# A mixer-and-experts layer on one core: the conv input is projected third, from rows without the shift, and the shift is added behind the projection

## The edit

The order of the transfers becomes ada 0, ada 1 (now the two scale blocks), h, ada 2, ada 3 (now the shift blocks), q, and so on. x is scaled as soon as the scale vector is there (`scaledT`), h is projected from that, and the shift joins `hT` later. What the shift adds to the conv input is one row, shift @ w_h: it is made by eight matmuls of the broadcast shift vector, copied, turned into a column `h_shift`, and added as the bias of ScalarE's copy of h. Both row tiles of x are turned before ada 1, and TensorE turns the identity 44 times at the start and 8 times more before ada 1. The names of the semaphores and of the tile `h_shift` [128 x 4] are left out below.

```diff
@@ -23,6 +23,8 @@
 SLOTS = 32
 RING = 7
 SMALL_AT = 6
+WARM = 44
+WARM_MORE = 8
 
 
 def hybrid_retention_moe_layer(nc, x, c, positions, ada_w, ada_b, norm_mix_g, norm_ffn_g, w_in, conv_w, conv_b,
...
@@ -62,11 +64,17 @@
 
 
 
-    units = [("ada", u) for u in range(4)]
     column_sets = ("q", "k", "v", "g", "b", "c", "h")
-    used = ("q", "k", "h", "c", "b", "v", "g")
-    for i, name in enumerate(used):
-        units += [("win", column_sets.index(name))] + ([("ada", 4 + i)] if i < 6 else [])
+    used = ("h", "q", "k", "c", "b", "v", "g")
+    ada_block = (2, 3, 0, 1) + tuple(range(4, 12))
+    vector_of = (1, 1, 0, 0) + tuple(u // 2 for u in range(4, 12))
+
+    def win_unit(name):
+        return "win", column_sets.index(name)
+
+    units = [("ada", 0), ("ada", 1), win_unit("h"), ("ada", 2), ("ada", 3), win_unit("q"), ("ada", 4),
+             win_unit("k"), ("ada", 5), win_unit("c"), ("ada", 6), win_unit("b"), ("ada", 7), ("ada", 8),
+             win_unit("v"), ("ada", 9), win_unit("g")]
     win_turn = {name: i + 1 for i, name in enumerate(used)}
     units += [("wout", 0), ("wout", 1), ("ada", 10), ("ada", 11)]
     BY_DVE = range(4, 12)
...
@@ -140,12 +148,14 @@
 
 
         decay = front([H, S])
+        scaledT = decay.rearrange("p a c -> p (a c)").rearrange("p (j s) -> p j s", j=KD)
         kT = front([CT4, S])
         tmp_c, tmp_s = front([RW]), front([RW])
         assert taken[0] == KD * F
 
         b_sb = front([CT4, S])
         v_sb = front([TT, RW])
+        shift_part = v_sb[:, 0, :]
         u_pad = front([CT4, S + KC - 1])
         trig = front([2, TT, HALF])
         trig_arg = front([4, 2, TT, HALF])
...
@@ -332,6 +349,9 @@
 
             return y_ret[:, k, :] if k < CT4 else qT[:, k - CT4, :]
 
+        def pair_bank(u):
+            return 6 if u == 2 else 0
+
         def unit_used(n):
 
             kind, u = units[n]
...
@@ -372,8 +392,9 @@
                 if n >= RING:
                     sp.wait_ge(*unit_used(n - RING))
                 rows = {"ada": ada_rows, "win": win_rows, "wout": wout_rows}[kind]
+                block_of = ada_block[u] if kind == "ada" else u
                 sp.dma_start(ring[n % RING][:, :].rearrange("p (j f) -> p j f", j=KD),
-                             rows[:, :, u * U:(u + 1) * U]).then_inc(ring_full[n % RING], 16)
+                             rows[:, :, block_of * U:(block_of + 1) * U]).then_inc(ring_full[n % RING], 16)
 
             def load_gate(k, ex):
                 sp.dma_start(gate_slot[k], expert_view(gate_rows, ex)).then_inc(gate_full[k], 16)
...
@@ -520,7 +541,6 @@
                 return last
 
             pe.wait_ge(consts, 1)
-            pe.wait_ge(c_ready, 1)
 
             def ada(u, dst=ps_part):
                 w = unit(("ada", u))
...
@@ -544,14 +564,14 @@
                     pe.wait_ge(fold_read, u)
                 both = part[:, :, :].rearrange("p a c -> p (a c)")
                 for j in range(KD):
-                    last = nc.tensor.transpose(banks(0, 2)[:, j * P:(j + 1) * P], both[:, j::KD], ident[:, :])
+                    last = nc.tensor.transpose(banks(pair_bank(u), 2)[:, j * P:(j + 1) * P], both[:, j::KD], ident[:, :])
                 last.then_inc(fold_done, 2)
 
             def win_tokens(name, dst, between=None):
                 w = unit(("win", column_sets.index(name)))
                 for t in range(TT):
                     for j in range(KD):
-                        if name == used[0] and t == 0:
+                        if name == "q" and t == 0:
                             wait_hT(0, j)
                         last = mm(dst[:, t * U:(t + 1) * U], hT[:, j, t * P:(t + 1) * P], w[:, j, :],
                                   start=(j == 0), stop=(j == KD - 1))
...
@@ -607,40 +627,74 @@
                               src[:, 2 * i:2 * i + 2, :].rearrange("p m s -> p (m s)"), start=True, stop=True)
                 last.then_inc(done, 1)
 
+            def scaled_block(m, rows):
+                w = unit(("win", column_sets.index("h")))
+                for j in rows:
+                    if m == 0:
+                        pe.wait_ge(scaled_act if j % 4 < 2 else scaled_dve, j // 4 * 2 + 2)
+                    mm(ps_yT[:, m * S:(m + 1) * S], w[:, j, m * P:(m + 1) * P], scaledT[:, j, :],
+                       start=(j == 0), stop=(j == KD - 1))
+
+            for i in range(WARM):
+                nc.tensor.transpose(banks(0, 1)[:, 0:P], ident[:, :], ident[:, :])
+            pe.wait_ge(c_ready, 1)
             ada(0, partials(0))
             turn_x(0, TT, banks(2, 4))
+            turn_x(1, TT, banks(2, 4)).then_inc(xT_done, 1)
+            for i in range(WARM_MORE):
+                nc.tensor.transpose(banks(0, 1)[:, 0:P], ident[:, :], ident[:, :])
             ada(1, partials(1))
-            turn_x(1, TT, banks(2, 4)).then_inc(xT_done, 1)
             fold_pair(0)
+            pe.wait_ge(fold_read, 2)
+            scaled_block(0, range(KD))
+            scaled_block(1, range(KD))
             ada(2, partials(2))
+            scaled_block(2, range(KD // 2))
             ada(3, partials(3))
+            scaled_block(2, range(KD // 2, KD))
             fold_pair(2)
-            win_tokens("q", ps_p)
+            scaled_block(3, range(KD))
+            pe.wait_ge(shift_wide, 1)
+            w = unit(("win", column_sets.index("h")))
+            for j in range(KD):
+                q = j % 4
+                last = mm(banks(7, 1)[32 * q:32 * q + 32, :], c_wide[:, j, :], w[:, j, :],
+                          start=(j < 4), stop=(j >= 4))
+            last.then_inc(win_done, 1)
+
+            def turn_shift():
+                pe.wait_ge(shift_part_read, 1)
+                for m in range(CT4):
+                    last = nc.tensor.transpose(ps_s[:, m * P:(m + 1) * P], shift_part[:, m * P:(m + 1) * P],
+                                               ident[:, :])
+                last.then_inc(shift_turned, 1)
+
+            win_tokens("q", ps_p, between=turn_shift)
+            pe.wait_ge(h_shift_ready, 1)
             pe.wait_ge(rows_in, 16 * 4)
             nc.tensor.transpose(ps_s[:, 0:(KC + 3) * CT4], small_rows,
                                 ident[0:(KC + 3) * CT4, 0:(KC + 3) * CT4]).then_inc(smallT_done, 1)
             win_tokens("k", ps_q)
+            pe.wait_ge(h_read, 1)
             fold_unit(4)
+            pe.wait_ge(smallT_read, 1)
             pe.wait_ge(q_ready, 2 * TT)
-            win_channels("h", ps_p)
+            turn(q_rot, qT_done)
+            win_channels("c", ps_p)
+            pe.wait_ge(qT_ready, 1)
+            pe.wait_ge(k_ready, 2 * TT)
+            turn(k_rot, kT_done)
             fold_unit(5)
-            pe.wait_ge(smallT_read, 1)
-            turn(q_rot, qT_done)
-            pe.wait_ge(k_ready, 2 * TT)
-            win_channels("c", ps_q)
-            pe.wait_ge(qT_ready, 1)
-            turn(k_rot, kT_done)
-            pe.wait_ge(h_read, 1)
-            win_channels("b", ps_p)
+            win_channels("b", ps_q)
             fold_pair(6)
             pe.wait_ge(kT_ready, 1)
             scores(0)
             scores(1)
-            pe.wait_ge(u_ready, 1)
+            pe.wait_ge(b_ready, 1)
             win_tokens("v", ps_q, between=lambda: (scores(2), scores(3)))
             scores(4)
             scores(5)
-            pe.wait_ge(b_ready, 1)
+            pe.wait_ge(u_ready, 1)
             channel_block("g", ps_p, 0)
             scores(6)
             scores(7)
...
@@ -921,10 +975,15 @@
                     act.wait_ge(fold_done, u - 1)
                 nc.scalar.copy(part[:, u % 2, :], src).then_inc(part_read, 1)
 
-            def hT_by_act(src):
+            def scaled_by_act(src):
                 for j in (0, 1, 4, 5):
-                    nc.scalar.activation(hT[:, j, :], src[:, j * S:(j + 1) * S], ACT.Identity,
-                                         scale=scale_a[:, 0, j:j + 1], bias=modcol[:, 0, j:j + 1]).then_inc(hT_act, 1)
+                    nc.scalar.activation(scaledT[:, j, :], src[:, j * S:(j + 1) * S], ACT.Copy,
+                                         scale=scale_a[:, 0, j:j + 1]).then_inc(scaled_act, 1)
+
+            def hT_by_act():
+                for j in (0, 1, 4, 5):
+                    nc.scalar.activation(hT[:, j, :], scaledT[:, j, :], ACT.Identity,
+                                         bias=modcol[:, 0, j:j + 1]).then_inc(hT_act, 1)
 
             def channels(ap):
                 return ap.rearrange("p (m s) -> p m s", m=CT4)
...
@@ -932,25 +991,37 @@
             def tokens(ap):
                 return ap.rearrange("p (t n) -> p t n", t=TT)
 
-            for u in range(4):
-                part_copy(u, partials(u))
+            part_copy(0, partials(0))
+            part_copy(1, partials(1))
             act.wait_ge(xT_done, 1)
             act.wait_ge(scales_ready, 1)
-            hT_by_act(banks(2, 4))
+            scaled_by_act(banks(2, 4))
             act.wait_ge(trig_arg_ready, 1)
```

(62 more changed lines are left out.)

## The program it belongs to

```python
mod = silu(c) @ ada_w + ada_b                      # (1, 6144), six vectors
shift_m, scale_m, gate_m, shift_f, scale_f, gate_f = split(mod, 6)
h = rms_norm(x, norm_mix_g) * (1 + scale_m) + shift_m
q, k, v, g, b_gate, c_gate, h_conv = split(h @ w_in, 7)   # 512 columns each
y_ret  = silu(g) * group_norm(retention(rotary(q), rotary(k), v)) * beta_ret
u      = c_gate * h_conv
y_conv = group_rms(b_gate * (causal_conv3(u, conv_w) + conv_b)) * beta_conv
x = x + gate_m * (concat(y_ret, y_conv) @ w_out)
h = rms_norm(x, norm_ffn_g) * (1 + scale_f) + shift_f
x = x + gate_f * experts(h)      # top-1 of 4 groups, top-2 of its 8 experts, 32 experts in all
out = rms_norm(x, norm_final_g)
```

## Baseline

| what | before |
|---|---|
| median of 3 runs | 635.05 us (634.8 to 635.82) |
| the profiled execution | 636.05 us, its span 634.3 us |
| TensorE busy | 424.3 us, 67% of the span |
| VectorE / ScalarE busy | 199.5 us / 62.1 us |
| moved by DMA | 247.91 MB, mean 391 GB/s |
| DMA rate in 20 to 30 us / in 60 to 70 us | 387 / 387 GB/s |
| chain of waits that ended last | TensorE 57%, DMA 33%, SyncE's queue 4%, VectorE 4% |

### Its profile

One profiled execution on the slowest core, in us unless ns is written; L12 is line 12 of the kernel. 1 busy time (PEld: TensorE's weight loads), 2 busy tenths in 40 slices (PEclk: granted clock), 3 DMA queues, 4 the chain that ended last, 5 costly groups with the idle time before them and its releaser, 6 DMA issues.

```text
span 634.3 us, 6366 instructions
## 1 busy us (share of the span) xinstructions
PE 424.3 (67%) x2613; PEld 206.0 (32%) x2613; DVE 199.5 (31%) x336; ACT 62.1 (10%) x123; POOL 10.3 (2%) x54
## 2 busy tenths in 40 slices
PE   1689999999999862970495079209813960695384
PEld 0234788576465420420141024003401420241021
DVE  1056647779981610320041022103200410030203
ACT  3131010122131100000010001000100100010102
POOL 3020000000000000000000000000000000000000
PEclk9979999999998995996699579758975995698888
DMA  9999997959599999999999999999999999999993
GB/s 303 388 324 386 386 387 290 329 214 428 208 362 377 428 430 430 423 431 428 430 429 428 429 428 430 429 429 425 428 428 429 426 429 429 430 428 427 422 403 149
DMA packets 42608, 247.91 MB, mean 391 GB/s; under 512 B 5700, under 2 KB 5724, under 8 KB 29791
## 3 DMA queue, kind: packets, MB, share of 16 engines
q1 hardware_dynamic: 42590, 247.68, 95.8%
HBM read 246.63 MB, written 1.05 MB: 390 GB/s over the span
## 4 chain that ended last, share of the span: by engine, by line
PE 57%; DMA 33%; SPq 4%; DVE 4%; issue 1%; ACT 1%; DVEq 0%; ACTq 0%
DMA ring<-in_expert_w_gate 28%; PE ps L753 18%; PE ps L568 9%; PE ps L789 8%; PE ps L556 7%; PE ps L741 5%; PE ps L667 4%; DMA ring<-in_ada_w 4%; SPq L451 3%; DMA ring<-in_expert_w_down 2%; DVE arena L1343 1%; PE ps L775 1%; DVE arena L1399 1%; PE ps L539 1%; PE ps L547 1%
## 5 line engine op out<-in xcount | busy, mean ns | idle before, releaser
L753 PE MATMUL ps<-ring,arena 128*32 128x512 f32 x736 | 122.1, 650 | 155.6 <-DMA ring<-in_expert_w_gate 143.7
L753 PEld LDWEIGHTS ps<-ring,arena 128*32 128x32 f32 x736 | 34.0, 119 | 242.1 <-issue 240.5
L1384 DVE TENSOR_SCALAR arena<-arena 128x512 f32<-128x512 f32 x8 | 3.4, 426 | 233.2 <-ACT arena L1003 233.2
L753 PE MATMUL ps<-arena 128*32 128x512 f32 x224 | 64.8, 743 | 0.0
L789 PE MATMUL ps<-late_gate,arena 128*32 128x512 f32 x256 | 56.9, 594 | 11.0 <-DVE arena L1399 10.3
L789 PE MATMUL ps<-ring,arena 128*32 128x512 f32 x256 | 56.8, 594 | 0.0
L568 PE MATMUL ps<-late_gate,ring 128*128 128x256 f32 x256 | 56.7, 380 | 0.0
L568 PEld LDWEIGHTS ps<-late_gate,ring 128*128 128x128 f32 x256 | 48.2, 190 | 7.6 <-issue 1.1
L556 PE MATMUL ps<-ring,late_gate 128*128 128x512 f32 x96 | 43.8, 614 | 2.0 <-ACT late_gate L926 2.0
L747 PE MATMUL ps<-arena 128*128 128x512 f32 x64 | 29.6, 603 | 11.9 <-DVE arena L1395 10.1
L1083 DVE SCALAR_TENSOR_TENSOR part<-ring,cvec,part 128x512 f32<-128x512 f32 x48 | 36.1, 752 | 1.6
(11 more groups left out here) (211 smaller groups left out, 338.4 us busy)
## 6 DMA issues: line engine op xcount, KB each, us to landing
ring<-in_expert_w_up SPq DMA_DIRECT2D x32, 2048.0 KB, 26.4
ring<-in_expert_w_gate SPq DMA_DIRECT2D x16, 2048.0 KB, 14.4
arena<-in_expert_w_gate SPq DMA_DIRECT2D x16, 2048.0 KB, 18.9
ring<-in_expert_w_down SPq DMA_DIRECT2D x14, 2048.0 KB, 12.0
late_gate<-in_expert_w_down SPq DMA_DIRECT2D x14, 2048.0 KB, 34.0
ring<-in_ada_w SPq DMA_DIRECT2D x12, 2048.0 KB, 17.1
ring<-in_w_in SPq DMA_DIRECT2D x7, 2048.0 KB, 17.6
ring<-in_w_out SPq DMA_DIRECT2D x2, 2048.0 KB, 10.0
```

The lines of the kernel that those rows point to most:

```text
L753: last = mm(dst[SLOTS * k:SLOTS * (k + 1), :], xgT[:, j, SLOTS * k:SLOTS * (k + 1)], w[k][:, j, :], start=(j == 0), stop=(j == KD - 1))
```

## Timing with the edit

Faster: a run takes 0.5% less time than it did.

| | before | changed |
|---|---|---|
| median of 20 runs each | 636.12 us (634.38 to 638.83) | 632.65 us (629.56 to 636.15) |
| ratio, 95% interval | 1 | 0.995 (0.9935 to 0.9965) |
| first profiled execution | 636.05 us, span 634.3 us | 636.15 us, span 634.3 us |
| second profiled execution of the changed kernel | | 629.64 us, span 627.9 us |

The change is a gain of 0.5%, about 3.5 us, where 8 us were forecast. The changed kernel was profiled twice and took 636.15 and 629.64 us, close to the two ends of its range, so both profiles are compared with the kernel before by their stages, and not by the end alone. In the changed kernel h is third in the queue of transfers but the first matrix that TensorE projects; before, q and k came ahead of it.

What follows compares the result with a forecast made beforehand. TensorE sets the pace where the change acts, transfers set the end only in the expert stage. q 6 us later but 13.8 us of h gone gives net 8 us; clock effects left it at 8: 627 us, range 623 to 632.5.

Steps and rivals of the forecast that it cites:

- q's slow part: q ran at the lower clock for part of its time, 15.53 against 13.93 us for k; warming turns may save that 1.6 us.
- The forecast start of 43 us: Start of q on TensorE, 6 us later than before, with the 13.8 us of h gone behind it: net 8 us.
- busy without a gap from the fourth ada block on: Where the change acts, TensorE sets the pace and does not wait after the fourth ada block.
- Where the work before q was placed: Queue at 5.4 us per matrix: ada 1 18.5, h 23.9, shift blocks 29.3 and 34.7; h's blocks fill 24 to 42 us.
- The clock: The new h blocks may run into the lower clock and cost up to 7 us, partly hidden in the wait for ada 3.
- The rival that was named: h all at half clock, conv input holding up k and c, q 13 us later: about 637 us; no chance given.
- The warming: The identity turns on TensorE ahead of q may save the 1.6 us that q lost at the lower clock.
- Passed on behind q: VectorE's added work lies in idle time, the ring's releases move with TensorE; 8 us less transfer idle brings the end 8 us forward.

## Looking back

### Why the prediction had the direction right and the size wrong

The changed kernel was profiled twice, at 636.15 us and at 629.64 us. All times below are starts of work on TensorE, in us from the start of the span; "ada 1" is the second ada block, in the changed kernel the second scale block, and before, h was projected behind q and k:

| profile | ada 1 | first h block | q | output projection | first expert round | span |
|---|---|---|---|---|---|---|
| before | 18.49 | 67.54 | 37.05 | 151.51 | 208.94 | 634.3 |
| changed, first profile | 21.18 | 28.45 | 51.29 | 150.78 | 208.21 | 634.3 |
| changed, second profile | 20.55 | 26.22 | 47.12 | 146.61 | 202.40 | 627.9 |
| changed, no identity turns | 21.60 | 27.27 | 48.63 | 148.12 | 203.92 | 629.7 |
| changed, more identity turns | 21.05 | 28.42 | 49.31 | 148.80 | 204.60 | 629.8 |
| before, 44 turns in front | 18.66 | 69.05 | 38.50 | 153.02 | 210.44 | 635.6 |

**The main cause.** The kernel gained because TensorE does h's matmuls (13.81 us before) in the time in which it had waited for the shift blocks: from q to the output projection it needs 99.49 us now and needed 114.46 us. The difference of 14.97 us is h (13.81) and q's slow part (1.60), less the turn of the shift row (0.44). So every start of q ahead of 37.05 + 14.97 = 52.02 us is a gain at the output projection: 0.73 us at 51.29 us, 4.90 us at 47.12 us. The forecast start of 43 us would have been 9 us on this scale. The forecast took 8: it counted h alone and left q's slow part open. Those 1.60 us were saved in all four changed profiles, with and without the turns, since q (7.07 and 6.87 us in its two halves) now runs behind the low stretch of the clock. Before, TensorE was not busy without a gap from the fourth ada block on, as the forecast said: it waited twice more, 0.69 and 1.96 us, and only then reached q at 37.05 us. The gain was small because q started at 47.12 to 51.29 us and not at 43 us.

**Where the work before q was placed: the step that failed.** The forecast had ada 1 at 18.5 us, h from 24 us and q near 43 us. In the second profile, with the full clock up to q, q starts 4.1 us later than that, in two pieces, about 2.2 us of landing and 1.9 us of TensorE's own work.

- Landing: ada 1 started at 20.55 us, 2.05 us late, and the path from there to h took 5.67 us, which puts h at 24.2 us if it had started at 18.5 us. The forecast carried the landing times of the old queue over by counting transfers of 5.4 us. In four profiles with the new queue ada 1 started on its landing at 20.55 to 21.60 us, in two with the old at 18.49 and 18.66 us. The trace records sixteen shares of a transfer. The eighth of the second transfer landed at 17.5 us before and at 17.5 and 17.8 us in the two executions of the changed kernel, but the last at 18.4 us before and at 21.1 and 20.5 us after. Two shares trail the rest: fourteen had landed by 18.9 and 18.5 us, the other two at 20.5 and 21.1 us and at 20.4 and 20.5 us. The transfers were slower just then: over 14 to 20 us they ran at 360 to 373 GB/s with the new queue and at 390 and 389 GB/s with the old. The lag went down the queue, so the two shift blocks landed at 32.1 and 38.3 us in the first profile and at 31.3 and 36.7 us in the second, where 29.3 and 34.7 us had been forecast. The Trainium skill ("DMA: Bandwidth & Descriptors", "Why a DMA increments its semaphore by 16 and not by 1") says that the engines of a transfer finish independently and that only the full count of 16 means that all has landed. By that a wait ends with the slowest share, and so it is here: in the first profile the last share landed at 21.13 us and ada 1 started at 21.18 us.
- Size of TensorE's own work: from the first h matmul to q it took 20.90 us in the second profile, and 19 us had been left for it. The forecast had h and the two shift blocks fill 24 to 42 us, 18 us; they took 18.15 us (14.45 for the four h blocks, 1.85 for each shift block). To that it added 1 us each for the fold and the shift matmuls, which gives 44 us and not the 43 us that it took. The fold took 0.89 us, the eight shift matmuls 1.85 us. So 1 us is a slip in the sum and 0.85 us the shift matmuls, put too small.

**The clock: named as a risk, its size too wide, its cost real.** The forecast said that the low stretch could fall on the h blocks and cost up to 7 us. It did in the first profile: 9.09 against 7.14 us for blocks 0 and 1, 2.76 against 1.97 us for ada 1, 1.99 against 1.18 us for the fold, 3.55 us in all. The wait for ada 3, the second shift block, hides little of it: in both profiles the block had landed before TensorE came to it, but only just. Without the 3.55 us TensorE would have come to it at 37.8 us in the first profile, 0.5 us ahead of its landing at 38.3 us, so I estimate the net cost at 3 us. The changed kernel without the turns, at the full clock, did wait for this block, 0.40 us. In the second profile no stretch of the first 225 us was at the lower level. So the gain is 0 us in one profile and 6 us in the other, and the median of 3.5 us lies between; how often the low stretch falls on h was not counted over the other executions.

**The rival that was named.** The forecast's other outcome was about 637 us, with q 13 us later than before, all of h at half clock and the conv input holding up k and c. The first profile looks like it, q 14.24 us later and 636.15 us, but for other reasons: only h blocks 0 and 1 met the low stretch, the rest was landing and TensorE's own work, and k and c were not held up, since from q to the end of b's projection both profiles take 59.56 us without a gap.

**The warming.** The forecast gave it at most 1.6 us. Without it the changed kernel took 0.9923 (0.9895 to 0.9951) of the time before, and put into the kernel before alone it gave 0.9999 (0.998 to 1.0018). It bought nothing that can be measured.

**Passed on behind q: right.** VectorE, the ring and the transfers took nothing back. Over all six profiles the first expert round follows the output projection by the same distance but for the gather (57.42 or 57.43 us with the slow gather, 55.79 or 55.80 us with the fast one), and the span follows the first expert round: in the four changed profiles, in the order of the table, 0.7, 6.5, 5.0 and 4.3 us ahead of before there became 0, 6.4, 4.6 and 4.5 us at the end. The transfers' idle time from 95 us on fell from 20 to 12 us in the second profile. What had not been foreseen is a low stretch of the clock further on: the gather's sixteen matmuls took 3.84 us in the three profiles whose output projection began before 149 us, and 5.46 or 5.47 us in the other three. It adds 1.6 us to the gain there. Three against three does not show that the earlier start is the reason.

**What stays open.** Why two shares of the second transfer trail by 2 to 3 us with the new queue was not tried. Candidates are the other column blocks (2 and 3 in place of 0 and 1) and the h matrix behind them; the turns of the identity are ruled out, since without them the last share came at 21.6 us. The loading of instructions is no candidate for it: in three of the four profiles no 16 KB packet of the instruction queue ran between the start and 29 us. That the lag goes with the queue rests on four profiles against two. With the 44 turns in front of the kernel before the third transfer came 1.5 us late (25.43 against 23.92 us); there one share alone trailed, and a 16 KB packet of the instruction queue had run from 22.3 us for 1.1 us, where before the first such packet ran at 40.3 us. Nor was it tried whether less work ahead of q, for instance the shift matmuls placed behind q, would give back their 1.85 us.

### What to carry to other kernels

Work moved into a wait gains only what is left of the wait after everything else in it is placed end to end: list each piece with its measured duration, small matmuls too, and set the sum against the landing that opens it. A landing time of a reordered queue is not the old one shifted by whole transfers; the wait ends with the last of sixteen shares, and a range should allow some 2 to 3 us for it where a chain hangs on one transfer. If the stage behind is rigid (here 99.49 us in each of four profiles), the start of its first matmul is the one number to forecast.

### What the runs showed of the hardware that was not expected

- The first ada block took 3.44 us in the kernel before and 3.64 us in the changed kernel without the early turns, and 1.92 us in the changed kernel with 44 or 56 turns ahead of it. With 44 turns ahead in the kernel before it took 2.51 us, with the granted clock at 0.57 in 14 to 18 us. The windows print 1.00 over the two slow blocks, but the trace's first record of the clock begins at 16.3 and 18.6 us in these two executions, so that 1.00 is no reading.
- The same program fell to the lower level at 22.2 us in one execution and not at all before 225 us in another, with the same instructions in the same order and a landing 0.63 us earlier.
- More turns did not prevent the fall: with 56 and 12 turns ahead the clock was still low for 3.4 us from 21.1 us on, after a wait of 2.06 us for a transfer. In the second profile of the changed kernel it stayed up after a wait of 2.33 us, in the first it fell after one of 3.27 us, so the length of the wait alone does not tell whether it falls.
